# GpSimd instead of VectorE multiplies the late query units of a streaming encoder by their inverse norms

## The edit

The multiplication `q * r` of the eight late units of each part (24 in all) leaves VectorE's program and enters GpSimd's, at the head of the same loop index, before that index's weight splitting and before `group0_low`. On GpSimd it also waits for all earlier normalisations (`fin_done`), since two engines now raise that count. The normalisations ahead of attention stay on VectorE.

```diff
--- before.py
+++ after.py
@@ -723,6 +723,18 @@
                 nc.gpsimd.tensor_tensor(xt_lo[:, 2:4, tok], o_sb[:, 0:2, tok], hi, ALU.subtract)\
                     .then_inc(group0_free, 1)
 
+            def late_normed(s, n):
+
+                d = s.late_unit(n - 1)
+                if d is None:
+                    return
+                m, nb, oi = EARLY + d // 2, d % 2, s.o0 + 8 + d
+                pool.wait_ge(fin_done, oi)
+                pool.wait_ge(r_ready, oi + 1)
+                pool.wait_ge(z_free, s.z_unit(m, nb) + 1)
+                q = qt_sb[:, SLABS[m][1] // 2 % 2, SLABS[m][1] % 2, nb * s.NB:(nb + 1) * s.NB]
+                nc.gpsimd.tensor_tensor(q, q, rr[:, oi % 2, 0:s.NB], ALU.mult).then_inc(fin_done, 1)
+
             nc.gpsimd.memset(wpool[:, :, :], 0.0).then_inc(wpool_zero, 1)
             done = 0
             for s in shapes:
@@ -737,6 +749,7 @@
                     if block_id in (EARLY - 3, EARLY - 1):
                         windows(s, (block_id - EARLY + 3) // 2)
                 for n in range(len(s.units)):
+                    late_normed(s, n)
                     for block_id in before.get(n, ()):
                         done += 1
                         low1(block_id, done)
@@ -1883,26 +1896,17 @@
                 nc.vector.tensor_tensor(xt_lo[:, 4:8, tok], o_sb[:, 2:6, tok], hi, ALU.subtract)\
                     .then_inc(mix_low, 1)
 
-            def late_normed(s, n):
-                d = s.late_unit(n - 1)
-                if d is not None:
-                    normed(s, EARLY + d // 2, d % 2)
-
             def attend(s):
                 last = len(s.units) - 1
                 for n in range(last + 1):
                     if n < last:
                         softmax_top(s, n + 1)
-                    if s.dense_first(n):
-                        late_normed(s, n)
                     if n == s.mix_at:
                         pool_low(s, 0)
                     denominators(s, n)
                     t = n - s.out_at
                     if n >= 1:
                         outputs(s, n - 1)
-                    if not s.dense_first(n):
-                        late_normed(s, n)
                     if n == s.mix_at:
                         pool_low(s, 1)
                     if 0 <= t < s.nt:
```

## The program it belongs to

```python
def mixer_inputs(x, norm_g, w_in, q_norm, k_norm):
    z = rms_norm(x, norm_g) @ w_in                     # (L, 1024) @ (1024, 1408)
    u, q, k, v = split(z, [256, 768, 192, 192])
    return u, rms_norm(q, q_norm), rms_norm(k, k_norm), v      # norms over head_dim 64
...
    s = q @ k.T * HEAD_DIM ** -0.5 - slope * dist      # banded, 12 query heads, 3 kv heads
    m = maximum(max(s), sink)
    p = exp(s - m);  o = (p / (sum(p) + exp(sink - m))) @ v
...
    h = x + concat(pool_mix(u), o) @ w_out
    y = h + (silu(rms_norm(h) @ w_gate) * (rms_norm(h) @ w_up)) @ w_down
```

## The kernel as it stood

| | |
|---|---|
| median of three runs | 2220.64 us (2217.91 to 2220.72) |
| profiled execution, its own time | 2224.12 us |
| profiled execution, span | 2222.3 us |
| TensorE matmul busy | 2132.3 us, 96% of the span |
| VectorE busy | 1333.7 us, 60% |
| ScalarE busy | 937.2 us, 42% |
| GpSimd busy | 944.1 us, 42% |
| chain that ended last, by engine | PE 80%; DVE 11%; ACT 5%; issue 2%; POOL 1%; DMA 1% |
| late units of part 0, 97 to 174 us | PE busy 72.98 us, DVE 43.12, ACT 53.76, POOL 9.56; granted clock 0.96 |
| late units of part 1, 880 to 958 us | PE busy 74.45 us, DVE 46.11, ACT 54.84, POOL 11.43; granted clock 1.00 |
| output product in the loop, part 0, 174 to 222 us | PE busy 45.79 us, DVE 43.19, ACT 31.19, POOL 9.16; granted clock 1.00 |

### One profiled run, no edit

The page is one execution under the profiler, slowest core; times in us unless marked ns, Lnnn a source line. Parts: engine busy times, 40 slices in busy tenths (PEclk is TensorE's granted clock), DMA queues, the critical chain, the costliest instruction groups (busy, mean ns, idle before and its releaser), DMA issues.

```text
span 2222.3 us, 34414 instructions
## 1 busy us (share of the span) xinstructions
PE 2132.3 (96%) x11991; PEld 1894.5 (85%) x11991; DVE 1333.7 (60%) x2375; ACT 937.2 (42%) x2070; POOL 944.1 (42%) x626
## 2 busy tenths in 40 slices
PE   6999999999999999999999999999899889999998
PEld 6876799999999989767999999999887578899997
DVE  3558565555555444686756555564566876766675
ACT  4566353233232345773523233232467444343442
POOL 2411364355443414013644445444241356565663
PEclk9999999999999999999999999999999999999999
DMA  4101031122211233011221122211432113232321
GB/s 139 48 28 67 21 95 57 57 75 66 85 57 57 79 120 114 20 58 38 67 86 57 57 76 66 85 57 39 153 100 77 46 38 102 71 113 74 96 76 62
DMA packets 194387, 160.04 MB, mean 72 GB/s; under 512 B 7005, under 2 KB 176906, under 8 KB 194282
## 3 DMA queue, kind: packets, MB, share of 16 engines
q1 hardware_dynamic: 191326, 149.58, 22.2%
q10 hardware_dynamic: 2956, 9.08, 1.1%
HBM read 149.66 MB, written 9.07 MB: 71 GB/s over the span
## 4 chain that ended last, share of the span: by engine, by line
PE 80%; DVE 11%; ACT 5%; issue 2%; POOL 1%; DMA 1%; SPq 0%; DVEq 0%; ACTq 0%; POOLq 0%
PE ps L796 25%; PE ps L798 24%; PE ps L797 24%; DVE s_sb L1835 2%; DVE negmax L1840 2%; ACT s_sb L1371 2%; PE ps L810 1%; PE ps L903 1%; PE ps L941 1%; DVE h L1676 1%; DVE kt_sb L1757 1%; DVE xt_lo L1883 1%; PE ps L919 1%; ACT pt_sb L1388 1%; PE ps L970 1%
## 5 line engine op out<-in xcount | busy, mean ns | idle before, releaser
L643 POOL TENSOR_TENSOR ring_lo<-raw,ring_hi 128x512 fp32r<-128x512 f32 (+1 forms) x276 | 415.9, 1515 | 409.9 <-ACT ring_hi L1237 341.9
L1676 DVE TENSOR_TENSOR h<-ps,h 128x512 f32<-128x512 f32 (+1 forms) x476 | 322.1, 686 | 142.9 <-PE ps L798 138.8
L643 POOL TENSOR_TENSOR ring_lo<-st,ring_hi 128x512 fp32r<-128x512 f32 x198 | 267.2, 1358 | 316.7 <-ACT ring_hi L1237 316.1
L796 PE MATMUL ps<-xt_hi,ring_hi 128*128 128x384 f32 (+1 forms) x1152 | 377.8, 328 | 6.7 <-DVE h L1676 4.1
L798 PE MATMUL ps<-xt_hi,ring_lo 128*128 128x384 f32 (+1 forms) x1152 | 374.2, 325 | 0.0
L797 PE MATMUL ps<-xt_lo,ring_hi 128*128 128x384 f32 (+1 forms) x1152 | 374.2, 325 | 0.0
L643 POOL TENSOR_TENSOR w_lo<-raw,w_hi 128x1024 fp32r<-128x1024 f32 x66 | 160.0, 2426 | 314.8 <-ACT w_hi L1214 314.7
L796 PE MATMUL ps<-w_hi,act_hi 128*128 128x512 f32 x704 | 281.8, 400 | 8.7 <-DVE act_lo L1989 6.2
L1237 ACT ACTIVATE ring_hi<-st 128x512 fp32r<-128x512 f32 x198 | 124.3, 631 | 371.7 <-DVE st L1929 276.8
L798 PE MATMUL ps<-w_hi,act_lo 128*128 128x512 f32 x704 | 280.9, 399 | 0.0
L797 PE MATMUL ps<-w_lo,act_hi 128*128 128x512 f32 x704 | 280.7, 399 | 0.0
(11 more groups left out here) (205 smaller groups left out, 4032.7 us busy)
## 6 DMA issues: line engine op xcount, KB each, us to landing
raw<-in_w_gate SPq DMA_DIRECT2D x66, 512.0 KB, 5.3
raw<-in_w_up SPq DMA_DIRECT2D x66, 512.0 KB, 3.9
raw<-in_w_down SPq DMA_DIRECT2D x66, 512.0 KB, 3.3
raw<-in_w_in SPq DMA_DIRECT2D x33, 512.0 KB, 4.1
raw<-in_w_out SPq DMA_DIRECT2D x24, 512.0 KB, 4.2
h<-in_x_prompt SPq DMA_DIRECT2D x16, 512.0 KB, 7.6
out<-h ACTq DMA_DIRECT2D x16, 512.0 KB, 2.6
xload<-in_x_prompt SPq DMA_DIRECT2D x10, 512.0 KB, 6.0
```

What stands on the lines that cost most here:

```text
L643: nc.gpsimd.tensor_tensor(lo, raw, hi.bitcast(F32), ALU.subtract).then_inc(done, 1)
L796: nc.tensor.matmul(out, w_hi, m_hi, start=first, stop=False, skip_group_check=onto)
L1676: nc.vector.tensor_tensor(out, ps[0:rows, bank, :], out, ALU.add).then_inc(d_free, 1)
```

## On the chip

Run time stayed within half a per cent, up by 0.17%.

| | before | after |
|---|---|---|
| median | 2220.82 us (2217.91 to 2224.27, 18 runs) | 2225.48 us (2220.52 to 2227.39, 18 runs) |
| profiled execution, its own time | 2224.12 us | 2224.85 us |
| profiled execution, span | 2222.3 us | 2223.1 us |
| TensorE busy | 2132.3 us | 2132.1 us |
| VectorE busy | 1333.7 us | 1327.3 us |

The ratio is 1.0017, 95% interval 1.0010 to 1.0023: 3.8 us slower, 2.2 to 5.1. The two profiled executions differ by 0.8 us, less than the medians, so the traces are compared stretch by stretch.

The account below looks back on a forecast made before the run. The prediction took TensorE to bound the attention loop, busy 73 of 77 us in part 0's late units. Its terms, 2.4 - 1 - 1, came to nearly nothing: 2221 us, range 2216 to 2227, within 0.2% at 0.79.

Parts of the forecast that it names:

- The last multiplication ahead of the second output weight block: First output tile: TensorE waits 1.3 us for split weights, partly absorbed; 0.8 us in each part, 2.4 us lost.
- The softmax that starts earlier: Multiplication at 114.03 leaves VectorE, so the chain to TensorE's wait for squares starts 0.47 us earlier; 1 us gained.
- The clock: Behind part 0's 2.72 us wait: a shorter wait may avoid the clock's fall, some 3 us; a third counted, 1 us.
- GpSimd beside VectorE: GpSimd working beside VectorE may stretch some short operations, by some tenths of a microsecond; not in the sum.

## Afterwards

### Why the time stayed within 0.2% of before as predicted, and where the sum went wrong

The prediction was 2221 us, with 2216 to 2227 as its range and "within 0.2%" as the likeliest outcome. Measured were 2225.48 us and a ratio of 1.0017: inside both, but 3.8 us slower (2.2 to 5.1) where the sum came to about 0.4. So the change can be measured, and its interval, 1.0010 to 1.0023, reaches past the 0.2%. The cost that was priced is there; the gains that were set against it are not, and two costs that the sum did not have came on top. That the time stayed inside is owed to the small size of all terms against 2221 us and to the width of the range, not to the sum: in this much it was luck.

The kernel has three parts, each a third of the tokens with its own attention loop, and eight multiplications in each loop. The main cause of the loss is the place of the multiplications in GpSimd's program. With all 24 left on GpSimd and only the weight splitting of the same loop index put ahead of them, the kernel took 0.2 us more than before (-2.0 to 2.7) instead of 3.8. The order acts in three places.

**The last multiplication ahead of the second output weight block: right in mechanism and size.** The prediction had TensorE wait 1.3 us for the splitting, of which a later wait would absorb some, 0.8 us in each of three parts. (Its own terms give 1.2: 170.9 + 1.1 + 2.35 - 173.16.) The trace has a wait of 1.31 us on the low half of the weights, and TensorE falls back by 0.73, 0.72 and 1.18 us, 2.6 us in all against 2.4. Part 2 absorbs less than assumed. With only these last multiplications on GpSimd the same 2.65 us stood in the trace, though the time moved by only 0.7 us (-1.3 to 2.7), so this share is shown by the position of TensorE's work and not separately by the time. The multiplication of 384 columns took 1.01 us against the 1.1 us that had been estimated, the splitting 2.38 against 2.35.

**The softmax that starts earlier: this step failed.** The prediction read that one multiplication on VectorE stood directly ahead of a softmax whose chain ends at TensorE's wait for the squares, and gave back 0.5 us in each of two parts. The chain is real: with GpSimd's multiplications cut to 8 columns, and with the splitting put first everywhere but at the loop's first index, the wait in part 1 fell from 2.03 to 1.65 us, and that in part 0 from 2.72 to 2.49 and 2.51. In the changed kernel it rose to 2.32, because the third multiplication of the part, now on GpSimd, runs from 899.93 to 900.95 beside the short operation on `esink` that releases ScalarE, and that one takes 0.90 instead of 0.16 us. The 0.74 us are about the 0.67 by which 2.32 exceeds 1.65. With the splitting put first at the first index alone, the same multiplication made an operation on `negmax` last 0.83 us, and the wait was 2.33. The stretched step falls in part 0 too, at 116.90, 0.91 us. Even with the splitting first everywhere the wait was 2.08: there the second multiplication falls on such an operation (0.67 us). What VectorE gained by losing 0.55 us it lost, and more, by waiting for the engine that took the work over.

**The clock: the step failed with its sign.** The prediction counted 1 us for a fall of the granted clock that might be avoided behind part 0's wait of 2.72 us. That wait stayed at 2.71 us; in the profiled execution the clock did stay at 1.00 there, but it stood between 0.62 and 0.81 behind waits of 2.72 to 2.75 us in the five other traces that have such a wait, that of before among them, and at 0.79 and 0.81 behind 2.49 and 2.51 us, so the wait's length does not settle it in part 0 and no gain can be credited. In part 1, where the prediction had no fall, it came: behind 2.32 us the clock was 0.79 over 8 us, and TensorE lost 1.85 us. In eight traces of eight kernels it fell behind waits of 2.32, 2.33 and 2.49 us in part 1 and stayed at 1.00 behind 1.65, 1.65, 2.02, 2.03 and 2.08. The three kernels in which it fell measured 3.3 to 5.1 us over before, the other four between -1.3 and 1.8. That the fall and the longer wait go together in these traces is shown; how often each execution falls was not, since one is profiled for each kernel. The mean granted clock of all executions points the same way. A fall to 0.79 over 8 us is worth 0.0008 of it, and it was 0.9923 with the last multiplication on VectorE and 0.9925 with the splitting first at the first index alone, against 0.9929 and 0.9934 for the kernel before, run beside them; in the four kernels without the fall it was within 0.0003 of before. For the changed kernel no executions of before with their clocks stand beside it.

**GpSimd beside VectorE: the "some tenths of a microsecond" were too small, and the sum left them out.** It is the same kind of stretching as above, at another place. At the first loop index the multiplication pushes a splitting of 2.38 us back, from 104.54 to 105.72 in part 0 although the part began 0.88 us earlier, and it lands on the operation on `negmax`, 2.01 us for a usual 0.16; in part 1 the one on `esink` lasts 2.31 us. ScalarE's exponentials start late and TensorE loses 0.78 and 0.92 us. In part 2 the splitting had lain on such an operation before (1.73 us at 1659.80) and is moved off it onto a `COPY` (2.22 us for a usual 0.29), and 0.74 us come back. With the splitting first at the first index alone, parts 0 and 1 lost nothing there, and part 2 lost 0.58.

The Trainium skill, in SBUF — State Buffer, section Who interferes with whom, says that VectorE and GpSimd share a pair of ports, that a VectorE instruction with two SBUF inputs contends with a GpSimd instruction that reads SBUF, that `copy` can contend as well, and that `tensor_reduce` does not. The traces agree: the stretched ones are `TENSOR_TENSOR` of two SBUF tiles and `COPY` (0.29 to 2.22 us), while the reductions kept their 1.22 us and the operations that read the scores from PSUM their 1.41.

The lags of the changed kernel, 2.6 at the end, 1.0 at the start and 1.85 by the clock, come to 5.5 us in one execution against 3.8 measured (2.2 to 5.1). The difference of 1.7 us was not assigned. Part 1 gave 0.66 us back behind the clock's fall, but part 0 lost 0.36 and part 2 0.60 us more at other units, and with these the loops come to 5.8; the rest may lie between executions, for the clock also falls outside the loops, and at other places in the trace of before (0.79 over 236.50 to 244.50) than in that of after (0.79 over 1592.00 to 1600.00).

### What to carry to other kernels

A multiplication that moves to a second engine takes its waits with it: what stands behind it in that engine's program, here a weight splitting that had finished nearly 7 us ahead of its use, now ends when the multiplication's input does. Before work goes from VectorE to GpSimd, mark the short VectorE operations on SBUF that release another engine, and count each that would start under a GpSimd operation as lasting until that operation ends. A relief of half a microsecond in a chain is worth nothing when the same operation on the other engine falls on that chain's last short step.

### What the runs showed of the hardware

- An operation on four elements a partition, 0.16 us alone, lasted 2.01 and 2.31 us, up to the end of a GpSimd subtraction of 2.38 us; a copy of 256 elements of 0.29 us lasted 2.22. In the three loops of the changed kernel the operations of VectorE on two SBUF tiles that began under one of GpSimd ended 0.02 to 0.09 us behind it, the copies 0.15 us behind. GpSimd's multiplication of 384 columns hardly lengthened: 1.01 us, 1.11 at most.
- The granted clock, taken over 8 us, behind one idle stretch of TensorE of about 2.7 us was 0.62, 0.79, 0.81 and 1.00 in single executions of different kernels, and behind 2.03 us in part 1 it stayed at 1.00, while behind 2.32 us it was 0.79, for 1.85 us. Part 0's fall, deep in the trace of before and absent in that of after, shifts these two traces by 2.8 us against each other, more than most of the costs under study.
- The length of a wait alone did not decide: behind one of 1.85 or 1.86 us at the end of part 2's loop the clock was 0.79 in the three kernels that have the last multiplication ahead of the splitting, and 1.00 in the five others. It hardly moved the time: from ahead of that wait to 50 us behind it the three lost 0.2 us against before.
